# Expert products as three passes of high and low parts, with weights in nine 8 KB pieces

### What is the reference?

```python
def expert_block(args):
    xb, e = args                      # 128 rows of tokens, one expert
    return (jax.nn.silu(xb @ w_gate[e]) * (xb @ w_up[e])) @ w_down[e]
# w_gate, w_up: 32 x 1024 x 256;  w_down: 32 x 256 x 1024, float32
...
y_rows = lax.map(expert_block, (x_rows, block_expert)).reshape(n_rows, d)
return jax.ops.segment_sum(y_rows * row_w[:, None], row_token, num_segments=t + 1)[:t]
```

### Which lines change?

The gate, up and down weights are loaded in pieces of 8 KB per partition into nine slots (gate and up of four of the eight chunks, the other four, down). ScalarE copies each piece rounded to `F32R` (high part), and a subtraction gives the rest (low part), written over the loaded piece: VectorE does it for the two gate-and-up pieces, GpSimd for the down piece. The transposed rows and the transposed gated product are split in the same way by ScalarE and VectorE. Each product is three `F32R` passes: high by high, low by high, high by low. There are three row buffers in place of two, and rows are gathered three blocks ahead. The last expert's rows are transposed in the last unrolled block, its gate and up weights are loaded ahead of the loop, and its down products come after the loop (for more turns: at the head of the next). Routing's tiles are freed so that three of the five high buffers take their place.

```diff
-SLOTS = 4
+RAW, HIGH, ROWS = 9, 5, 3
...
+        raw = st.sb("w_raw", [P, RAW, 4 * HALF])
+        low = over_again(nc, "w_low", [P, RAW, 4 * HALF], F32R, ends_at(nc))
+        high = [st.sb(f"w_high{i}", [P, 4 * HALF], F32R) for i in range(2)]
+        with ExitStack() as tmp:
+            route_act, route_pe, route_dve = route(nc, k, st, plan_ready, rows_ready, routed, tmp)
+        high += [st.sb(f"w_high{i}", [P, 4 * HALF], F32R) for i in range(2, HIGH)]
...
-        wgu = st.sb("wgu", [P, SLOTS, 2, KD, FF])
-        wd = st.sb("wd", [P, SLOTS, 2, D])
...
+        pieces = [(0, 0), (0, 1)]
+        for b in range(1, FIXED):
+            pieces += [(b, 0), (b, 1), (b - 1, 2)]
+        pieces.append((FIXED - 1, 2))
...  # GpSimd
-                for b in range(FIXED + 1):
-                    if b + 2 < FIXED:
+                def low_down(b):
+                    n = at[b, 2]
+                    pool.wait_ge(high_set, n + 1)
+                    nc.gpsimd.tensor_tensor(low[:, n % RAW, :], raw[:, n % RAW, :], high[n % HIGH][:], ALU.subtract).then_inc(low_pool, 1)
...
+                for b in range(FIXED):
+                    if b >= 1:
+                        low_down(b - 1)
+                    if b >= 2:
+                        scatter_of(b - 2)
+                    if b + ROWS <= FIXED:
 
                         pool.wait_ge(x_turned, b + 1)
-                        gather(b % 2, k.rows_i[:, b + 2:b + 3])
-                    if b >= 1:
-                        pool.wait_ge(y_act, b)
-                        pool.wait_ge(y_dve, b)
-                        scatter((b - 1) % 2, k.slots_i[:, b - 1:b])
+                        gather(b % ROWS, k.rows_i[:, b + ROWS:b + ROWS + 1])
...  # SyncE
+                for n, (b, part) in enumerate(pieces):
+                    if n >= RAW:
+                        sp.wait_ge(used, n - RAW + 1)
+                    load(n % RAW, bass.ds(l * E + b, 1), part)
...  # TensorE
-                    for c in range(KD):
-                        last = nc.tensor.matmul(k.ps[:, 2 + s, :].rearrange("p (i n) -> p i n", i=2), xT[:, s, c, :], wgu[:, ws, :, c, :],
-                                                start=(c == 0), stop=(c == KD - 1))
+                    for c in range(4):
+                        hi, lo = xT_hi[:, xs, 4 * part + c, :], xT_lo[:, xs, 4 * part + c, :]
+                        nc.tensor.matmul(out, hi, w_hi[:, :, c, :], start=(part == 0 and c == 0), stop=False)
+                        nc.tensor.matmul(out, lo, w_hi[:, :, c, :], start=False, stop=False)
+                        last = nc.tensor.matmul(out, hi, w_lo[:, :, c, :], start=False, stop=(part == 1 and c == 3))
...
+                    gate_up(b % 2, b % 2, at[b, 0], 0)
+                    pe.wait_ge(x_in[(b + 1) % ROWS], 16 * ((b + 1) // ROWS + 1))
+                    turn_x((b + 1) % ROWS)
+                    pe.wait_ge(low_dve, 2 * b + 2)
+                    gate_up(b % 2, b % 2, at[b, 1], 1)
                     if b >= 1:
-                        down_of(b - 1)
+                        pe.wait_ge(low_pool, b)
+                        pe.wait_ge(ht_low, b)
...
+                        down(at[b - 1, 2])
...  # ScalarE
                 for b in range(FIXED):
...
                     if b + 1 < FIXED:
+                        high_of((b + 1, 0))
+                        high_of((b + 1, 1))
...
+                    take_x((b + 1) % 2)
...
+                    silu(b % 2)
+                    high_of((b, 2))
                     act.wait_ge(h_turned, b + 1)
+                    take_h()
...  # VectorE
                 for b in range(FIXED):
+                    if b + 1 < FIXED:
+                        low_of((b + 1, 0))
+                        low_of((b + 1, 1))
                     dve.wait_ge(silued, b + 1)
...
                     gate(b % 2)
+                    dve.wait_ge(xt_high, b + 2)
+                    low_x((b + 1) % 2)
...
+                    dve.wait_ge(ht_high, b + 1)
+                    low_h()
```

More of the change, by code:

```diff
@@ L1444, in route @@
[L1444 to L1454, removed]
@@ L1455, in route, with sb @@
-    be, none = st.sb("be", [P, BLK]), st.sb("none", [P, BLK])
-    ends = st.sb("ends", [P, E])
-    ended = st.sb("ended", [P, 1])
+    def sb(name, shape, dtype=F32):
+        return tmp.enter_context(nc.sbuf_tensor(name, shape, dtype))
+    gm, gs, gx, m1, m2, ss, e2, den = (sb(f"tok{i}", [P, T]) for i in range(8))
+    gd, goh = sb("gd", [P, T, G]), sb("goh", [P, T, G])
+    el, el2, o1, o2, t8 = (sb(f"exp{i}", [P, T, EG]) for i in range(5))
+    big = sb("big", [P, T, G, EG])
+    M1, M2 = (sb(f"sel{i}", [P, T, G, EG]) for i in range(2))
@@ new lines, in route @@
+    MM = sb("MM", [P, T, G, EG], BF16)
+    lt, ones, masks_set = sb("lt_b", [P, P], BF16), sb("ones_b", [P, P], BF16), st.sem("masks_set")
+    R, Ri = sb("R", [P, T, E]), sb("Ri", [P, T, E], I32)
+    pos_i = sb("pos_rows", [P, T, 2], I32)
+    cnt, nb, pe_, start = (sb(f"cnt{i}", [P, E]) for i in range(4))
+    ni = sb("ni", [P, E], I32)
+    pmi, pbi = sb("pmi", [P, T, 2], I32), sb("pbi", [P, T, 2], I32)
+    pos = sb("pos", [P, T, 2])
+    pm, pb = sb("pm", [P, T, 2]), sb("pb", [P, T, 2])
@@ L1458, in route @@
+    hotp = sb("hotp", [P, T, 2, P], BF16)
+    hotb = sb("hotb", [P, T, 2, BLK], BF16)
+    token = sb("token", [P, T, 2, 2, BLK], BF16)
+    be, none = sb("be", [P, BLK]), sb("none", [P, BLK])
+    ends = sb("ends", [P, E])
+    ended = sb("ended", [P, 1])
     ended_ready, ended_turned, totals_ready = st.sem("ended_ready"), st.sem("ended_turned"), st.sem("totals_ready")
@@ new lines, in experts @@
+        high_set, low_dve, low_pool, used = st.sem("high_set"), st.sem("low_dve"), st.sem("low_pool"), st.sem("used")
+        x_turned, xt_high, xt_low = st.sem("x_turned"), st.sem("xt_high"), st.sem("xt_low")
+        silued, h_ready, h_turned, ht_high, ht_low = (st.sem("silued"), st.sem("h_ready"), st.sem("h_turned"), st.sem("ht_high"),
+                                                      st.sem("ht_low"))
+        y_act, y_dve, y_out = st.sem("y_act"), st.sem("y_dve"), [st.sem("y_out0"), st.sem("y_out1")]
@@ new lines, in experts @@
+        cleared, idx_due, gather_due, scatter_due, load_due = (st.sem("cleared"), st.sem("idx_due"), st.sem("gather_due"),
+                                                               st.sem("scatter_due"), st.sem("load_due"))
+        weights_used = st.sem("weights_used")
+        idx = st.sb("idx", [P, 2], I32)
+        xg = st.sb("xg", [P, ROWS, D])
+        xT_hi = st.sb("xT_hi", [P, 2, KD, P], F32R)
+        xT_lo = st.sb("xT_lo", [P, 2, KD, P], F32R)
+        sg = st.sb("sg", [P, FF])
@@ new lines, in experts @@
+        hh = st.sb("hh", [P, FF])
+        hT_hi = st.sb("hT_hi", [P, 2, P], F32R)
+        hT_lo = st.sb("hT_lo", [P, 2, P], F32R)
+        y = st.sb("y_out", [P, 2, D])
+        pieces = [(0, 0), (0, 1)]
+        for b in range(1, FIXED):
+            pieces += [(b, 0), (b, 1), (b - 1, 2)]
+        pieces.append((FIXED - 1, 2))
+        N = len(pieces)
+        at = {piece: n for n, piece in enumerate(pieces)}
+        arrivals, counts = [], [0] * RAW
+        for n, (_, part) in enumerate(pieces):
+            counts[n % RAW] += 16 if part == 2 else 32
+            arrivals.append(counts[n % RAW])
@@ L1628, in more, with gu_view, dn_view @@
+        DN, GU = N - 1, (N, N + 1)
+        LS, LX, LR = FIXED % 2, FIXED % 2, (FIXED + 1) % ROWS
+        LY = 1 - LS
+        assert FIXED % 2 == 1
+        even = FIXED // 2
+        gathers = len(range(LR, FIXED + 1, ROWS))
+        def gu_view(w):
+            return w.rearrange("p (i c n) -> p i c n", i=2, c=4)
+        def dn_view(w):
+            return w.rearrange("p (c n) -> p c n", c=2)
         def more(eng, turn):
@@ L1645, in scatter, with scatter_of @@
                                             bounds_check=2 * S - 1, oob_is_err=False).then_inc(y_out[s], 16)
+                def low_down(b):
+                    n = at[b, 2]
+                    pool.wait_ge(high_set, n + 1)
+                    nc.gpsimd.tensor_tensor(low[:, n % RAW, :], raw[:, n % RAW, :], high[n % HIGH][:], ALU.subtract).then_inc(low_pool, 1)
+                def scatter_of(b):
+                    pool.wait_ge(y_act, b + 1)
+                    pool.wait_ge(y_dve, b + 1)
+                    scatter(b % 2, k.slots_i[:, b:b + 1])
                 nc.gpsimd.memset(xg[:], 0.0).then_inc(cleared, 1)
@@ L1649, in _ @@
                 pool.wait_ge(rows_ready, 1)
-                gather(0, k.rows_i[:, 0:1])
-                gather(1, k.rows_i[:, 1:2])
-                for b in range(FIXED + 1):
-                    if b + 2 < FIXED:
-                        pool.wait_ge(x_turned, b + 1)
-                        gather(b % 2, k.rows_i[:, b + 2:b + 3])
-                    if b >= 1:
-                        pool.wait_ge(y_act, b)
-                        pool.wait_ge(y_dve, b)
-                        scatter((b - 1) % 2, k.slots_i[:, b - 1:b])
```

(196 more changed lines are left out.)

110 lines of the change are left out of this document (35 added, 75 removed).

### What did one profiled run look like?

One profiled execution on the slowest core, in us unless ns is written; L12 is line 12 of the kernel. 1 busy time (PEld: TensorE's weight loads), 2 busy tenths in 40 slices (PEclk: granted clock), 3 DMA queues, 4 the chain that ended last, 5 costly groups with the idle time before them and its releaser, 6 DMA issues. The chain is left out here.

```text
span 2283.9 us, 25133 instructions
## 1 busy us (share of the span) xinstructions
PE 1957.5 (86%) x9384; PEld 1333.6 (58%) x9384; DVE 759.8 (33%) x1496; ACT 617.3 (27%) x1325; POOL 250.5 (11%) x322
## 2 busy tenths in 40 slices
PE   5999988788985999998279999887889579999970
PEld 4889956555872444444068898664568544444430
DVE  4430246756333000000353112675653410000005
ACT  4212234345211222221042122443442112222211
POOL 3000001200000111111030000031000011111102
PEclk9999979999986999999679999998999789999995
DMA  6111010020016888884351111000100468888725
GB/s 225 56 37 57 20 74 1 1 84 1 37 47 264 315 323 329 326 323 167 152 160 37 56 38 66 29 1 32 52 10 38 167 249 330 327 317 319 299 76 233
DMA packets 104561, 324.16 MB, mean 142 GB/s; under 512 B 29168, under 2 KB 52976, under 8 KB 84720
## 3 DMA queue, kind: packets, MB, share of 16 engines
q1 hardware_dynamic: 86000, 288.87, 33.5%
q0 software_dynamic: 18432, 33.60, 3.9%
HBM read 301.36 MB, written 54.53 MB: 156 GB/s over the span
## 5 line engine op out<-in xcount | busy, mean ns | idle before, releaser
L1724 PE MATMUL banks<-wgu,xT 128*128 128x512 f32 x1024 | 458.5, 601 | 6.6 <-ACT xT L1794 6.6
L1724 PEld LDWEIGHTS banks<-wgu,xT 128*128 128x128 f32 x1024 | 192.7, 193 | 227.6 <-issue 227.6
L1736 PE MATMUL banks<-wd,hT_ff 128*128 128x512 f32 x512 | 230.6, 593 | 2.9 <-ACT hT_ff L1801 2.9
L1851 DVE TENSOR_TENSOR hh<-sg,banks 128x256 f32<-128x256 f32 x64 | 27.0, 421 | 492.0 <-ACT sg L1798 492.0
L444 PE MATMUL banks<-h_hi,w_hi 128*128 128x512 f32 x448 | 179.2, 400 | 7.7 <-DVE h_lo L568 7.7
L445 PE MATMUL banks<-h_lo,w_hi 128*128 128x512 f32 x448 | 177.5, 396 | 0.0
L446 PE MATMUL banks<-h_hi,w_lo 128*128 128x512 f32 x448 | 177.3, 396 | 0.0
L779 PE MATMUL banks<-QK 66*128 66x512 f32 (+7 forms) x384 | 165.7, 545 | 6.0 <-PEq L164 6.0
L1736 PEld LDWEIGHTS banks<-wd,hT_ff 128*128 128x128 f32 x512 | 92.4, 190 | 96.5 <-issue 94.5
L459 PE MATMUL banks<-w_hi,h_hi 128*128 128x260 f32 (+1 forms) x512 | 144.6, 282 | 0.0
L460 PE MATMUL banks<-w_lo,h_hi 128*128 128x260 f32 (+1 forms) x512 | 144.4, 282 | 0.0
(11 more groups left out here) (314 smaller groups left out, 3046.4 us busy)
## 6 DMA issues: line engine op xcount, KB each, us to landing
wgu<-in_expert_w_gate_dram SPq DMA_DIRECT2D x64, 1024.0 KB, 7.7
wgu<-in_expert_w_up_dram SPq DMA_DIRECT2D x64, 1024.0 KB, 10.9
wd<-in_expert_w_down_dram SPq DMA_DIRECT2D x64, 1024.0 KB, 4.9
w_ring<-in_w_in_dram SPq DMA_DIRECT2D x18, 1024.0 KB, 5.4
yg<-y_rows SPq DMA_DIRECT2D x16, 1024.0 KB, 7.2
x_saved<-x_res SPq DMA_DIRECT2D x8, 1024.0 KB, 11.6
x_res<-x_saved SPq DMA_DIRECT2D x2, 4096.0 KB, 12.2
wo<-in_w_out_dram SPq DMA_DIRECT2D x2, 4096.0 KB, 13.3
```

Source lines behind the costliest of these rows:

```text
L1724: last = nc.tensor.matmul(k.ps[:, 2 + s, :].rearrange("p (i n) -> p i n", i=2), xT[:, s, c, :], wgu[:, ws, :, c, :], start=(c == 0), stop= ...
L1736: last = nc.tensor.matmul(k.ps[:, 5 + m, :], hT[:, s, c, :], wd[:, ws, c, m * HALF:(m + 1) * HALF], start=(c == 0), stop=(c == 1))
```

### How long did it take before?

| what | value |
|---|---|
| median of three runs | 2284.73 us |
| profiled execution: its own time, its span | 2285.75 us, 2283.9 us |
| TensorE busy over the span | 1957.5 us (86%) |
| VectorE, ScalarE, GpSimd busy | 759.8, 617.3, 250.5 us |
| experts' stage, layer 0: first gate product, last result copied | 717.86 us, 1102.7 us |
| TensorE waits for the gather of the rows of the last expert, layer 0 | 8.30 us, until 1083.41 us |
| DMA while the first four experts' weights load, 685 to 710 us | 410 to 432 GB/s at a share of 0.99 to 1.03 |
| GpSimd `TENSOR_SCALAR ssq` of 128x1 at 1163.22 us, at 1164.12 us | 0.19 us, 1.28 us |
| VectorE's operation on `x_res` and `gain` (both SBUF) | 1164.08 us, for 1.28 us |

### What happened to the run time?

New time over old: 0.9566, so faster.

| | before | after |
|---|---|---|
| median | 2284.49 us (2278.92 to 2295.32, 4 runs) | 2186.88 us (2178.57 to 2193.30, 4 runs) |
| profiled execution: span | 2283.9 us | 2179.0 us |
| one block of the steady stretch | 11.40 us | 9.90 us |
| layer 0: first gate product to the 31st block's transposes of the gated product | 352.4 us | 310.5 us |
| layer 0: from there to the first load of the next stage | 43.7 us | 40.3 us |

The ratio of the times is 0.9566, 95% interval 0.953 to 0.9601: 97.6 us faster. The two stages give 47.1 + 47.5 = 94.6 us of the profiled pair. Its spans differ by 10.3 us more, and layer 0's stage had already begun 10.8 us earlier in the later trace; no edited code runs before it.

What follows compares the result with a forecast made beforehand. TensorE was taken to bound the experts' stage. Blocks at 10.35 us in place of 11.40 save 65 us, the last expert's part 20 us: 2285 - 85 = 2200 us, range 2160 to 2245 us in 8 of 10 cases.

Steps and rivals of the forecast that it cites:

- TensorE's own pace: Experts' blocks: twelve products, each 0.16 us cheaper as three passes, save 1.9 us, so TensorE alone would allow 9.5 us.
- the last 0.15: Experts' blocks: the step from 10.2 us per block, reckoned from engines taking turns, to the 10.35 us taken.
- The turns: Experts' blocks: VectorE's subtraction of two SBUF operands shuts GpSimd out; GpSimd 5.07 us, VectorE's two low parts 4.6 us.
- the forecast's chain: Experts' blocks: 6.6, SiLU 0.5, high part 1.9, GpSimd 5.07, low parts 4.6, gate 0.4, x 1.3: 20.4 us over two blocks.
- slow case: Experts' blocks: VectorE's lows also hold back GpSimd's gather and scatter, 12.0 us per block, 2302 us; chance of slower 0.06.
- the forecast's other case: Experts' blocks: without any lock between VectorE and GpSimd, 9.7 us per block, kernel about 2160 us.
- the rows turned ahead: End of the experts' stage: last expert's rows come 8.3 us earlier, products cheaper; estimated 10 us per layer, 20 together.

### Why the prediction held in sum and missed in two of its terms

**The main cause.** The kernel is 97.6 us faster because TensorE, which bounded the experts' blocks, does each 512-column product in three passes of 0.233 us in place of one float32 product of 0.86 us. With the passes alone put back to one float32 product and everything else of the change kept, a block took 11.40 us again and the kernel 2271.5 us, against 2281.5 for the kernel before on the same chip and 2186.9 for the change. Measured, the 31 blocks of a layer went from 352.4 to 310.5 us. The forecast named this and put TensorE's own pace at 9.5 us; 9.48 to 9.49 us was measured wherever nothing else stood in its way.

**GpSimd and VectorE take turns, and the circle closes through GpSimd's DMA issues.** The forecast built a chain from TensorE's start over ScalarE, GpSimd's subtraction and VectorE's two low parts to the next x, 20.4 us in two blocks or 10.2 us per block, and took 10.35 without saying what the last 0.15 are for. Measured, the block is 9.90 us. The turns were right: VectorE's first low part starts 1.44 us before GpSimd's subtraction ends, lasts 3.59 us and ends 2.15 us after it. The sizes were too large. From the end of the high part on the forecast had 5.07 + 4.6 + 1.7 us; measured were 4.63 us for GpSimd's subtraction, 4.36 us from its end to the end of the low parts and 1.46 us for gate and low part of x. So the mis-sized terms are above all the subtraction, priced by two of another stage, and the 0.15 added at the end.

The path that binds was wrong as well. GpSimd's subtraction starts 0.34 us after its high part is ready, when its own gather has been issued; without that wait the forecast's chain would give 9.74 us per block (an estimate: the 19.82 us of the two blocks between TensorE's starts at 895.92 and 915.74 us, less 0.34, halved). The circle that does bind runs from one of GpSimd's subtractions to the next. It is the route that the forecast kept for its slow case, the low parts holding back GpSimd's two DMA issues: 1.0 us each before, 2.87 and 1.91 now. The slow case had 12.0 us for it, subtraction, low parts and 2.3 us for issues one behind the other. But the issues go on beside the low parts, and the second ends only 0.9 us after them: 4.63 + 2.87 + 1.91 + 0.5 of gaps = 9.90 us. That this circle is the bound was shown: with only half of the down weights loaded, GpSimd's operation at 4.62 us gave 9.90 us per block and the same at 3.60 us gave 9.49, 26 us for the kernel.

The runs show the two engines in turn; what they share they don't show. The Trainium skill, "SBUF — State Buffer", section "SBUF: two separate sides", has it that a VectorE operation with two SBUF inputs and a GpSimd operation that reads SBUF exclude each other for the whole instruction. The trace agrees: wherever the two subtractions overlap in the change (60 times, by 0.8 to 2.6 us), VectorE's ends 2.15 or 2.16 us after GpSimd's, and beside GpSimd's fills, which read nothing, it took 2.29 us even with 1.6 us of overlap.

**DMA is a limit, sooner than was reckoned.** The forecast had DMA allow 9.7 us per block (0.85 of 11.40). With GpSimd's subtraction replaced by fills, blocks ran at 9.48 us until the loaded pieces were used up and then at 10.34 us on average, ScalarE waiting for weights, and the kernel stayed at 2187.8 us. Share times period is too hopeful: 327 GB/s at 0.85 would be 385 at full, but the full share moved 371 to 374. The reason isn't settled. The change also halved the runs of the gate and up weights from 8 to 4 KB; the attempt to undo this moved half of the partitions at a time, fell to 210 GB/s and so answers nothing. With the change as it is this limit shows only in the last four blocks of layer 0 (10.1 to 10.6 us) and the last six of layer 1 (9.9 to 10.3), since 9.90 us per block uses up the nine preloaded pieces that slowly. It also makes the forecast's other case wrong, about 2160 us if the two engines did not exclude each other: with fills that hold up nobody the kernel took 2188.

**The end of the stage gave less.** The forecast had 10 us per layer from the rows turned ahead. From the last transposes of the unrolled blocks to the next stage's first load it was 43.7 us before and 40.3 us after; another 1.7 us came at the head, where the first rows arrive sooner. The 8.3 us wait for the gather is gone, but others stand in its place. From the timeline after:

```profile
1021.43 0.77 PE L1793 MATMUL banks<-w_high,hT_hi 128*128 128x512 f32 x1 [5.22 <-issue]
...
1026.69 0.63 PE L1778 MATMUL banks<-w_high,xT_hi 128*128 128x512 f32 x1
1027.06 0.38 SPq L1740 DMA_DIRECT2D w_raw<-in_expert_w_down_dram  x1
...
1032.00 1.91 ACT L1850 ACTIVATE w_high<-w_raw 128x2048 fp32r<-128x2048 f32 x1 [4.39 <-DMA w_raw<-in_expert_w_down_dram]
...
1033.94 2.29 DVE L1924 TENSOR_TENSOR w_low<-w_raw,w_high 128x2048 fp32r<-128x2048 f32 x1 [6.22 <-ACT w_high L1850]
1036.15 0.41 DVE L1931 TENSOR_TENSOR hh<-sg,banks 128x256 f32<-128x256 f32 x1
...
1038.54 0.77 PE L1793 MATMUL banks<-w_high,hT_hi 128*128 128x512 f32 x1 [0.61 <-DVE hT_lo L1938]
```

TensorE stands still for 5.2 us until the split of the last fixed expert's down weights is done and its loop is entered, and comes out of it at half speed (records of 0.63 us, granted clock 0.50, the 1.2 GHz level), as the kernel before did after its wait for the gather (0.50 from 1083 to 1090 us). The last expert's down weights are only asked for at 1027.06 us, once their slot is free, and their split (to 1036.2 us) stands ahead of the gated product on VectorE. The forecast named this work and gave it no size of its own; the gain fell short of its 10 us by 4 to 5 us per layer. Which of these waits costs how much no run takes apart.

**The sum.** Blocks were forecast at 32.5 us per layer and gave 41.9 and 41.6; head and end at 10 and gave 5.1 to 5.9. 85 us forecast, 94.6 in the trace, 97.6 in the medians. The two misses, some 18 us too little on the blocks and 9 us too much on head and end, partly cancel, so that 2187 is nearer to 2200 than the terms deserve; either miss alone would still lie in the range of 2160 to 2245 us.

### What carries over to other kernels?

Where TensorE is busy all the time at full clock with float32 products, three passes of high and low parts pay if the splitting fits beside it; add the engines' loads not only one by one, but as turns on what they share, the DMA issues of GpSimd among them. Once the first bound is lifted, look at how far the next ones are behind: here TensorE stood at 9.49 us per block, the turns at 9.90 and DMA at about 10.3 once the preloaded pieces were gone. Lifting the turns alone gave 2188 us and lifting DMA alone 2181, against 2187; both together gave 2149. An edit meant to relieve one resource should be checked in the trace for what else it shortened.

### What did the runs show that I had not expected?

- GpSimd's subtraction over 128x2048 took 3.60 us with one tile as both operands, 4.62 us with two.
- The issue of an indirect DMA by GpSimd went from 1.0 to 2.87 us beside VectorE's subtractions of two SBUF tiles, and as much (2.80 us) where GpSimd itself only filled and subtracted nothing.
- A subtraction of two SBUF tiles on VectorE that starts while GpSimd subtracts ends 2.15 us after GpSimd's, whether they overlap by 0.8 or by 2.6 us.
- Two transfers over 64 partitions each moved 210 GB/s at a full DMA share; one over 128 partitions moved 371 (other edits the same).
